# Expert outputs through a DRAM table, gather for two pairs, 17 weight slots

**Profile.** One profiled execution on the slowest core, in us unless ns is written; L12 is line 12 of the kernel. 1 busy time (PEld: TensorE's weight loads), 2 busy tenths in 40 slices (PEclk: granted clock), 3 DMA queues, 4 the chain that ended last, 5 costly groups with the idle time before them and its releaser, 6 DMA issues.

```text
span 620.0 us, 8588 instructions
## 1 busy us (share of the span) xinstructions
PE 587.6 (95%) x3329; PEld 372.5 (60%) x3343; DVE 233.5 (38%) x585; ACT 134.6 (22%) x296; POOL 76.3 (12%) x98
## 2 busy tenths in 40 slices
PE   5999999999799999999799999999996999999994
PEld 4788888854454444444387888888444444444431
DVE  2341152302735544444222133363027255555432
ACT  3352322310401111111311112474013101111111
POOL 2000132200001111111001121243000011111110
PEclk9999999999799999999999997999998999999998
DMA  9997934233129999999966942310243499999801
GB/s 288 350 338 181 370 136 173 102 128 137 67 112 377 399 392 374 380 377 349 348 215 206 385 160 75 127 68 2 78 179 150 196 383 404 370 385 366 336 0 70
DMA packets 62925, 147.73 MB, mean 238 GB/s; under 512 B 9804, under 2 KB 43308, under 8 KB 54572
## 3 DMA queue, kind: packets, MB, share of 16 engines
q1 hardware_dynamic: 62892, 147.28, 65.6%
HBM read 146.22 MB, written 1.05 MB: 238 GB/s over the span
## 4 chain that ended last, share of the span: by engine, by line
PE 90%; DVE 3%; ACT 3%; issue 1%; DMA 1%; POOL 1%; DVEq 0%; POOLq 0%; SPq 0%; ACTq 0%
PE psum L396 79%; PE psum L1701 6%; PE psum L400 4%; ACT hs L691 1%; PE psum L1759 1%; ACT xT L723 1%; DMA const<-in_const_dram 1%; DVE arena L1222 0%; DVE arena L1246 0%; POOL rstd L606 0%; ACT arena L874 0%; ACT hs L711 0%; DVE h L1408 0%; DVE arena L1230 0%; DVE h L1126 0%
## 5 line engine op out<-in xcount | busy, mean ns | idle before, releaser
L396 PE MATMUL psum<-ring,arena 128*64 128x512 f32 (+2 forms) x1024 | 231.3, 567 | 1.4 <-ACT arena L867 1.4
L396 PEld LDWEIGHTS psum<-ring,arena 128*64 128x64 f32 (+2 forms) x1024 | 81.8, 140 | 140.2 <-issue 135.6
L396 PE MATMUL psum<-xT,ring 128*128 128x256 f32 x512 | 114.9, 385 | 0.0
L396 PEld LDWEIGHTS psum<-xT,ring 128*128 128x128 f32 x512 | 98.0, 193 | 15.3 <-issue 1.9
L396 PE MATMUL psum<-arena 128*128 128x128 bf16 (+5 forms) x756 | 94.3, 262 | 0.0
L396 PEld LDWEIGHTS psum<-arena 128*128 128x128 bf16 (+2 forms) x756 | 80.9, 164 | 4.0 <-issue 0.7
L660 POOL TENSOR_TENSOR arena<-arena 128x1024 bf16<-128x1024 f32 x14 | 29.9, 2139 | 243.2 <-DVE arena L1296 243.2
L396 PE MATMUL psum<-ring,xT 128*128 128x256 f32 x256 | 56.7, 380 | 0.0
L396 PEld LDWEIGHTS psum<-ring,xT 128*128 128x128 f32 x256 | 48.3, 190 | 6.8 <-issue 0.3
L728 ACT ACTIVATE arena<-psum 128x256 f32<-128x256 f32 (+5 forms) x52 | 24.0, 481 | 125.0 <-PE psum L396 124.5
L1246 DVE SCALAR_TENSOR_TENSOR arena<-psum,arena 128x1024 f32<-128x1024 f32 x14 | 18.0, 1283 | 82.7 <-ACT arena L874 82.7
(11 more groups left out here) (168 smaller groups left out, 378.2 us busy)
## 6 DMA issues: line engine op xcount, KB each, us to landing
ring<-in_moe_w_dram SPq DMA_DIRECT2D x96, 1024.0 KB, 8.4
ring<-in_w_in_dram SPq DMA_DIRECT2D x24, 1024.0 KB, 11.1
ring<-in_w_out_dram SPq DMA_DIRECT2D x8, 1024.0 KB, 12.7
ring<-in_nsa_cmp_k_dram SPq DMA_DIRECT2D x4, 1024.0 KB, 10.4
ring<-in_nsa_cmp_v_dram SPq DMA_DIRECT2D x4, 1024.0 KB, 11.9
const<-in_const_dram SPq DMA_DIRECT2D x1, 1030.0 KB, 9.1
h<-in_x_dram SPq DMA_DIRECT2D x2, 512.0 KB, 3.8
out_dram<-h SPq DMA_DIRECT2D x4, 256.0 KB, 2.1
```

Of the source, the lines that this page charges most:

```text
L396: return nc.tensor.matmul(o, lhsT, rhs, start=first, stop=last)
```

**Starting point.**

| what | value |
|---|---|
| time, median of 3 runs | 622.19 us (620.61 to 622.55) |
| the profiled execution's own time | 621.81 us |
| its span | 620.0 us |
| mean granted TensorE clock | 0.977 |
| busy PE / DVE / ACT / POOL | 587.6 / 233.5 / 134.6 / 76.3 us |
| moved by DMA | 147.73 MB, mean 238 GB/s |
| expert loads | 96 of 1024 KB, median 8.4 us from issue to landing |

**Task.**

```python
for layer in range(DEPTH):
    h = h + mixer(rms_norm(h, mix_norms[layer]), *params)
    h = h + hier_moe(rms_norm(h, ffn_norms[layer]), *moes[layer])
return rms_norm(h, final_norm)

def hier_moe(...):    # 4 groups of 4 experts; the best group, 2 experts in it per token
    combine = einsum('tk,tke->te', softmax(top_v) * g_w, one_hot(eid, 16))
    for e in range(16):
        hdn = silu(xt @ w1[e]) * (xt @ w3[e])            # 1024 -> 256
        out = out + combine[:, e:e + 1] * (hdn @ w2[e])  # 256 -> 1024
```

**Change tried.** Each pair's down result is copied to `y_sb` (ScalarE) and stored by a DMA of ScalarE's queue into a DRAM table `y_dram`, one row of 1024 per place; one more row holds zeros. VectorE works out for each token the two rows that belong to it (`slot_row`). After seven pairs GpSimd fetches with four indirect DMAs (two tiles, first and second expert) the tokens' rows into two ring slots, and VectorE adds them to h in SBUF, times the combine weight. Tokens whose expert is in the last pair fetch the zero row, and the last pair is scattered with four f32 matmuls into fresh banks, which VectorE adds to h.

The gather makes the rows of two pairs at once: 48 matmuls with 256 columns into banks 4 to 7, four times per layer. The hidden step is cut in two halves by the contraction, and its weights are loaded so: one slot holds the same half of w1 and of w3 of an expert, by two DMAs of 512 KB. Five more slots join the ring for the expert stage: four pieces of the mixers' work area and `xT`. The fetch takes the two ring slots that come free next behind the last w2; ten loads of layer 1's mixer use the other ring slots and the eleventh and twelfth wait until the fetch has been added. All norms but the last go tile by tile.

The loops over pairs are now written out on all engines. The core of the diff, in this order: GpSimd, the loads and their plan, ScalarE, VectorE (the table, then the adds), TensorE, VectorE at the end of the stage:

```diff
-            norm(1)
-            split_outputs(0)
+            def collect(layer):
+                pool.wait_ge(rows_ready, layer + 1)
+                pool.wait_ge(zero_stored, 32)
...
+                pool.wait_ge(y_stored, 16 * Y_PAIRS * (layer + 1))
+                for t in range(TT):
+                    for c in range(2):
+                        i = c * TT + t
+                        nc.gpsimd.indirect_dma_start(
+                            place(("y", layer, c))[:, t * D:(t + 1) * D], None, y_dram[layer][:, :],
+                            bass.IndirectOffsetOnAxis(ap=slot_row[:, i:i + 1], axis=0)).then_inc(y_gathered[i], 16)
...
+            def w13_parts(layer, e, half, dst):
+                for m in range(2):
+                    w = A[f"moe_w{1 + 2 * m}_{layer}"].rearrange("e (p k) n -> p e (k n)", k=KD)
+                    at = half * (SLOT // 2)
+                    yield (dst[:, m * (SLOT // 2):(m + 1) * (SLOT // 2)].unsqueeze(1),
+                           w[:, ds(e, 1), at:at + SLOT // 2])
...
+            w13(0)
+            for p in range(1, PAIRS - 1):
+                w13(p)
+                w2(p - 1)
+            w2(PAIRS - 2)
+            w13(PAIRS - 1)
+            w2(PAIRS - 1)
+            for s in SPARE:
+                free_slots.remove(s)
+            for c in range(2):
+                plan_load(("y", layer, c), 0)
...
+                def down_done(p, half):
+                    act.wait_ge(y_filled, 2 * (b0 + p) + half + 1)
+                    if half == 0 and Y_PAIRS * layer + p:
+                        act.wait_ge(y_stored, 16 * (Y_PAIRS * layer + p))
+                    nc.scalar.activation(y_sb[:, half * BANK:(half + 1) * BANK], bank_ap(half), ACT.Copy)\
+                        .then_inc(y_copied, 1)
+                def store(p):
+                    act.wait_ge(y_copied, 2 * (b0 + p) + 2)
+                    nc.scalar.dma_start(y_dram[layer][p * S2:(p + 1) * S2, :], y_sb).then_inc(y_stored, 16)
+                hidden_done(0)
+                for p in range(PAIRS - 2):
+                    turn_done(p)
+                    hidden_done(p + 1)
+                    down_done(p, 0)
...
+                    down_done(p, 1)
+                    store(p)
...
+                base = C("slot_base").unsqueeze(1).to_broadcast([P, TT, EXPERTS])
+                step(V.tensor_scalar(e_tmp, posm, float(CAP), 2.0 * EXPERTS * CAP, ALU.is_gt, ALU.mult))
+                step(V.tensor_tensor(e_tmp, e_tmp, posm, ALU.add))
+                step(V.tensor_tensor(e_tmp, e_tmp, base, ALU.add))
+                for c, hot in enumerate((hot1, hot2)):
+                    step(V.tensor_tensor(e_left, e_tmp, hot, ALU.mult))
+                    step(V.tensor_reduce(slot_f[:, c, :], e_left, AX, ALU.add))
...
+                for t in range(TT):
+                    for c, w in enumerate((w1, w2)):
+                        vec.wait_ge(y_gathered[c * TT + t], 16 * (layer + 1))
...
+                        V.scalar_tensor_tensor(out=h[:, t, :], in0=place(("y", layer, c))[:, t * D:(t + 1) * D],
+                                               scalar=w[:, t:t + 1], in1=h[:, t, :], op0=ALU.mult, op1=ALU.add)\
+                            .then_inc(y_added, 1)
...
+                gather(0)
+                hidden_half(0, 0)
+                hidden_half(0, 1)
+                for p in range(PAIRS - 2):
+                    hidden_half(p + 1, 0)
+                    turn_hidden(p)
+                    hidden_half(p + 1, 1)
+                    if p % GROUP_PAIRS == 0 and p + GROUP_PAIRS < PAIRS:
+                        gather(p // GROUP_PAIRS + 1)
+                    down_half(p, 0)
+                    if p == PAIRS - 3:
+                        turn_hidden(p + 1)
+                    down_half(p, 1)
+                p = PAIRS - 2
+                down_half(p, 0)
+                down_half(p, 1)
+                hidden_half(p + 1, 0)
+                hidden_half(p + 1, 1)
+                turn_hidden(p + 1)
+                down_half(p + 1, 0)
+                down_half(p + 1, 1)
...
+                for k, i in enumerate((0, 2, 1, 3)):
+                    vec.wait_ge(scattered, 4 * layer + k + 1)
+                    if k == 0:
+                        vec.wait_ge(y_added, 2 * TT * (layer + 1))
+                    piece = h[:, i // 2, (i % 2) * BANK:(i % 2 + 1) * BANK]
+                    V.tensor_tensor(piece, bank_ap(4 + i), piece, ALU.add).then_inc(h_updated, 1)
```

More of the change, by code:

```diff
@@ L291, in hybrid_kernel @@
[L291 to L303, removed]
+        loads, free_slots, last_load, slot_total = {}, list(range(NSLOT)), {}, [0] * len(slot_ap)
@@ L306, in hybrid_kernel, with place @@
+        def place(name):
+            return slot_ap[loads[name]["slot"]]
         jobs = Jobs(bank_filled, bank_emptied)
@@ L937, in _ @@
             moe(1)
-            squares_of_sums(4)
+            squares(4)
         @block.vector
@@ L1641, in moe @@
                 fill(ins, ("logits", layer))
-                for i in range(2, 4):
-                    seed(i)
                 pe.wait_ge(counters_set, 1)
@@ new lines, in gather, with hidden @@
+                        if k % 2:
+                            ins.then_inc(xg_filled, 1)
+                def hidden(bank, half, at, weights):
+                    for k in range(half * HALF, (half + 1) * HALF):
+                        if at is None:
+                            cols = 0
+                        else:
+                            cols = at % GROUP_PAIRS * S2
+                            if cols == 0 and k % 2 == 0:
+                                pe.wait_ge(xg_ready, 4 * (g0 + at // GROUP_PAIRS) + k // 2 + 1)
@@ new lines, in hidden, with hidden_half @@
+                            ins = mm(bank_ap(bank)[rows, :].rearrange("p (m n) -> p m n", m=2),
+                                     xg[:, k, cols + i * CAP:cols + (i + 1) * CAP], w[:, :, k % HALF, :],
+                                     k == 0, k == KD - 1)
+                    return ins
+                def hidden_half(p, half):
+                    if half == 0 and p >= 2:
+                        pe.wait_ge(turned_ready, b0 + p - 1)
+                    names = [("w13", layer, p, half, i) for i in range(2)]
+                    for name in names:
+                        wait_slot(name)
+                    hidden(2 + p % 2, half, p, [place(name) for name in names])\
+                        .then_inc(hid_filled if half else hid_half, 1)
@@ new lines, in down @@
+                def down(b, half, weights):
+                    for c in range(2):
+                        for i in range(2):
+                            rows = slice(i * CAP, (i + 1) * CAP)
+                            w = weights[i].rearrange("p (a b) -> p a b", a=2)
+                            ins = mm(bank_ap(half)[rows, :], turned[b][:, c * P + i * CAP:c * P + (i + 1) * CAP],
+                                     w[:, c, half * BANK:(half + 1) * BANK], c == 0, c == 1)
+                    return ins
@@ new lines, in down_half @@
+                def down_half(p, half):
+                    if half == 0:
+                        pe.wait_ge(turned_ready, b0 + p + 1)
+                        for i in range(2):
+                            wait_slot(("w2", layer, p, i))
+                    if b0 + p:
+                        pe.wait_ge(y_copied, 2 * (b0 + p - 1) + half + 1)
+                    down(p % 2, half, [place(("w2", layer, p, i)) for i in range(2)]).then_inc(y_filled, 1)
+                for bb in [("x", 1 + 2 * layer, 0), ("x", 1 + 2 * layer, 1), ("pos", layer), ("logits", layer)]:
```

636 lines of the change are left out of this document (295 added, 341 removed).

**Estimate beforehand.** TensorE was taken to bound the kernel, DMA nearly as tight. Terms -46.1 (loops), -2.5 (between layers), +1.0 (end), +4.8 and +9.0 (fetch), +1.0 (late weights) gave -32.8 from 621.8: 589.0 us, range 576 to 603.

**Effect.** The kernel now needs 3.4% less time.

The changed kernel takes 601.08 us (median of four runs, 598.62 to 601.89), the kernel before in the same comparison 621.53 (620.61 to 622.55): the ratio is 0.9664, with the 95% interval from 0.9631 to 0.9697. The forecast was 589.0, with a range of 576 to 603. So the change gains about 20 us where 32.8 were forecast, and the 12.9 us that are missing are what the rest of this text looks for. The profiled execution took 601.89 us, its span 600.1; before, these were 621.81 and 620.0.

A forecast was written before the change was run, and what follows sets the result against it.

The forecast's parts named there:

- The fetch: End of each expert stage: serial store, issue, gather and adds, 9.0 us late in layer 0, 4.8 in layer 1.
- The scatter's matmuls: Expert loop: seven pairs lose their twelve bf16 scatter matmuls, saving 17.8 us per layer.
- The gather of 256 columns: Expert loop: four two-pair gathers of 5.1 us replace eight of 3.2, saving 5.2 us; bounds 3.2 and 6.4 each.
- The turn: Expert loop: transposes of the combine weights go in seven pairs, saving 1.5 us, plus 0.65 for a smaller copy.
- The last pair's exposed chain: Between the last pair's hidden matmuls and its down: silu, gate, turn, copy and handovers take 1.7 us, adding 1.4.
- late weights: End of each expert stage: last weights land within 1 us of need; 0.5 us charged per layer.
- The seeds: Before each expert loop: removing four identity matmuls that seed h gives 0; bound 1 us lost at half clock.
- The seam: Between layers: squares per tile from SBUF, 5.4 us after the third scatter against 7.95 now, saving 2.5 us.
- A: Rival, end of the expert stages: the fetch is hidden under TensorE's work, 575 us; chance 0.14.
- B: Rival, expert stages: DMA becomes the bound at 349 GB/s, weights 7.8 us late per layer, 604 or 597 us; chance 0.22.
- C: Rival, expert loop: stores queue behind the weights, about 20 us per pair instead of 13.3, about 650 us; chance 0.04.
- D: Rival: two-pair gather costs 6.4 instead of 5.1, or loads after the fetch's slots hold up the mixer; 599 us, chance 0.10.

The follow-up runs named there:

- experiment 11: The changed kernel with the four identity matmuls per layer, whose result nobody uses, put back before each expert loop; 597.36 us, 0.9605 of the kernel before.
- experiment 4: The changed kernel with the first loads of layer 1's mixer held back until the fetched rows are added; 595.89 us, 0.9576 of the kernel before.
- experiment 2: The changed kernel with a second buffer for pair 6's y, so its copy need not wait for pair 5's store; 593.40 us, 0.9547 of the kernel before.
- experiment 6: The changed kernel with a second y buffer for pair 6 and the fetched rows added after the scattered part; 593.33 us, 0.9551 of the kernel before.
- experiment 8: The changed kernel with pairs 6 and 7 both scattered in f32, fetched rows still added first; 589.96 us, 0.9489 of the kernel before.
- experiments 12 and 10: 10: changed kernel plus second y buffer, last fetched piece added last, mixer 1's loads waiting, 588.58 us; 12: the same plus four unused identity matmuls, 584.46 us.

**Why the prediction was right, and where it wasn't.**

The direction held, and what was said of the loop held in its mechanism. The number did less well: 601.08 lies 2 us inside a range whose upper part took in two rivals, DMA as the bound and a dearer gather, of which the first did not happen and the second only in part. What went wrong instead were terms of the forecast itself. The fetch stayed within its bounds of 14 and 8 us, which alone reach to 597; that the other misses did not carry the sum past 603 is partly luck.

**What bounds the kernel, and the loop: right.** The scatter's matmuls went one for one, TensorE stayed the bound in both loops (busy 74.00 of 74.00 us), and no load of weights held it up. Of 22.5 us per layer, 20.6 and 20.1 came. The terms that were small by a bit:
- The gather of 256 columns takes 16.07 - 10.45 = 5.6 us in the chain, not 5.1 (106 ns assumed for a matmul; with the gap between them it is 117). Three in a layer make 1.5.
- The turn takes 0.37 instead of 0.30, six times: 0.4. The last pair's exposed chain was 1.85 against 1.7.
- The first gather of layer 1 took 18.20 - 10.45 = 7.75 us against 6.9.
- The 0.5 us charged for late weights did not come.

**The seeds: wrong.** The step "they did not lift the clock either", with a bound of 1 us, rests on layer 0, where the clock falls ahead of the gather in either kernel. In layer 1 the kernel before has 1.00 in the 11.5 us ahead of the first gather; the clock falls only as the gather begins, and is at 0.50 for 3.2 us of it:

```profile
464.00:475.50 11.50, 5.26 (x40) 2.93 (x39) 9.81 (x38) 5.39 (x13) 0.29 (x1) 1.00 0.59 240
...
476.00:477.00 1.00, 1.00 (x12) 1.00 (x11) 0.83 (x6) 0.00 (x0) 0.00 (x0) 0.50 0.00 0
```

After, it fell about 12 us ahead of the gather and stayed at 0.50 for the first 4.7 us of it. That made the stretch 1.4 us longer and the gather 0.7 longer than layer 0's. With the seeds back (experiment 11) the gather gains 2.3 us and the stretch 0.2, and two runs gain 0.006 (3.7 us), where the bound was 1 us. The seeds are not all that decides when the clock falls: in experiment 4, without them, it stayed at 1.00 up to 462 us, and the stretch took 14.0 us.

**The fetch: the mechanism right, its size wrong.** It was forecast as a serial chain, late in both layers and later in layer 0. In place of 9.0 and 4.8 us, the third add ended 297.94 - 285.1 = 12.8 and 591.4 - 584.3 = 7.1 us later than the scatter alone would allow. Step by step, counted from E, the end of down(6). In experiment 2's kernel, where ScalarE takes its copies at once, it ends 3.4 us behind down(5); so here at 268.9 and 568.5:
- *Stores.* Forecast landings were 3.8 to 5.5 us, with store(6) down at E + 8. In layer 0 both landed in 6.4 and 7.0, store(6) at 280.8, E + 11.9: 3.9 us late, and this is nearly the whole miss of layer 0. In layer 1, where nothing is loaded any more, store(6) took 2.60 and was down at E + 7.4. The landing under load was taken from single loads beside others; the expert loop's own loads took 9.1 in the median for twice the bytes, and showed that the queues were full.
- *Issues.* Four at 1.0 us with gaps of 0.3, 1.3 each, where 1.2 was guessed: right.
- *Landing of the rows.* In layer 0 13.8 us from store(6) down to the last row, forecast 1.2 + 3.8 + 3 x 2.8 = 13.4: right. In layer 1 12.2 against 9.2, because the last indirect DMA took 7.55 us though the core moved only 38 GB/s in the last 3.2 of them. That is the miss of layer 1. Why this DMA ends so late stays open: 5.28 to 7.55 us were seen for it in layer 1 over the kernels in which it ends the chain there, and no run was made to tell why.

**The seam: another 1.9 us.** From the third add to the first z matmul there are 6.6 us, not 4.7. The forecast took the tile-by-tile route of the earlier trace rows, but after the fetch both tiles are ready almost together and the chain runs through all 16 transposes, 3.68 us at a granted clock of 0.50. Where tile 0 was ready well ahead (experiment 6) the chain has eight transposes (1.77 us) and 4.6 us in all, as forecast.

**The edges.** +1.4 before layer 1's first gather goes with the clock that fell; -1.1 in mixer 1 and +0.5 before layer 0's are unexplained; the kernels here whose loads are not held back have 147.8 to 149.2 us for the same mixer.

Together: 1.9 + 2.4 in the loops, 3.8 + 1.9 in the seam, 2.1 at the end, 1.4 + 0.5 - 1.1 at the edges make 12.9.

**The rivals.** *A*, all hidden, did not hold, though experiment 8 came to it in layer 1. *B*, DMA as the bound, was priced from the 349 GB/s of a stretch of other loads. The measured 399 to 400 GB/s lie above that, and above the 382 of the forecast, so with 17 slots it is out. By the 358 GB/s that the Trainium skill gives in "DMA: Bandwidth & Descriptors" (Specifications) B would have held; the trace does not agree with it for this core, and the same page, under "Bandwidth", lists a single-core measurement of 425 GB/s with a note that it holds while the pair's other core is idle, which is the nearer of its figures here. *C*, stores in line behind the weights: a store under full load landed in 6.4 to 7.0 us, not in the 16 of a line of 17 slots, and ScalarE waited for one only three times, 16.3 us in all, each time at the end of a stage. The loads of that time take 10.8 us in the median, so the stores passed them. The rule of the same page (Queues, rings and completion order) that each DMA engine goes round the issuing queues in turn was quoted against C; the trace agrees. But sharing isn't free, and that is where 3.8 us went. *D* was partly real: the gather cost 5.6, a third of the way from 5.1 to 6.4, and the loads after the fetch's slots delayed nothing.

**What to carry to other kernels.**

A serial chain behind a loop is to be priced link by link under the load of its own moment, each DMA with its landing while the queues are full, and then the order at its end has to be chosen for what arrives last: the same adds in another order were worth 7 us, and the better order changed once the fetch was hidden. Loads that are let go earlier compete with the transfer that the path is waiting for, so an early start can cost more than it brings; but follow what is won to the end of the kernel, as in experiment 4 most of it was gone one stage later. Before matmuls are taken out of a stretch of little work, read the granted clock of every such stretch, not of one, and of the matmuls right behind it.

**What the runs showed of the hardware.**

- One core sustained 399 to 410 GB/s over 70 us with all 16 DMA engines busy, where loads of 4 KB rows are mixed with stores; the stretch of the earlier trace rows before had 382.
- Stores of 512 KB at the end of the changed kernel's stages landed in 2.6 us with 131 GB/s under way, in 6.3 with 210 GB/s, and in 6.4 and 7.0 with DMA full (400 and 350 GB/s).
- An indirect DMA of 128 rows of 4 KB holds GpSimd for 0.95 to 1.1 us, with 0.3 us to the next; the last of four landed 8.1 to 9.9 us after its issue beside the mixer's loads in layer 0, 5.3 to 7.6 in layer 1, where nothing else is loaded. With the loads held back layer 0 had 5.6 and 5.7 in experiments 12 and 10, and 7.3 in experiment 4; why the last is longer is open.
- The granted clock of the changed kernel fell to 0.50 while TensorE had little to do: it was there from 290 to 305 us, which is for the most part a wait of TensorE of 15.6 us, and from 456 to 472 us in layer 1. With four matmuls of which nobody uses the result it was there from 460 to 466 us, and the gather behind it ran at 1.00: 15.95 us instead of 18.20.
